# The pool branch and its half of z computed transposed, channels by frames

### What is the reference?

```python
mod = c @ w_ada[l] + b_ada[l]
shift, scale, gate = jnp.split(mod, 3, axis=-1)
h = rms_norm(x, norm_g[l]) * (1.0 + scale[:, None, :]) + shift[:, None, :]
proj = h @ w_in[l]                       # [q|k|v|u|z], 512 + 512 + 512 + 512 + 1024
...
a_out = chunk_attention(q, k, v, rel_bias[l])          # 8 heads of 64, 64-frame chunks, 8 chunks to the left
p_out = multiscale_pool(u, w_pool[l], pool_scale[l])   # trailing means over 2, 4, 8, 16 frames, minus the frame
y = jnp.concatenate([a_out, p_out], axis=-1) * jax.nn.silu(z)
x = x + gate[:, None, :] * (y @ w_out[l])
```

### What does the change do?

z1 is projected by 32 matmuls of 128 columns: the weights of the projection are loaded as weights, and hT is the moving data, so that z1 comes out with 128 channels on the partitions and frames along the bank, in four groups. The pool's matmuls swap their operands in the same way: u is the weight and the band matrix moves; of the band of the previous tile only the first 16 columns (frames) are multiplied, as the others are zero. VectorE's product of pool and z1 is written straight into the second half of yT. The turn of y, the copy after it and the transposing DMA handle 512 columns in place of 1024, and the last tile's turn of the pool half is gone. VectorE's wait for a free half of yb moves from the pool's product to attention's, and the output projection waits for the pool's product too.

```diff
@@ -142,7 +142,7 @@
         acc = late[:, 0:2048]
         gb_row = late[:, 2048:3072]
         yT = [late[:, 512 * i:512 * (i + 1)].bitcast(BF16) for i in range(NYT)]
-        yb = [late[:, 2048 + 512 * i:2560 + 512 * i].bitcast(BF16) for i in range(2)]
+        yb = [late[:, 2048 + 512 * i:2304 + 512 * i].bitcast(BF16) for i in range(2)]
         brow = xr[0]
         brow2 = late[:, 2048:3072]
         ng_bc = xr[1]
@@ -339,14 +339,8 @@
 
             def turn_y(j):
                 sp.wait_ge(S["yatt_set"], no(j))
-                sp.wait_ge(S["ypool_set"], no(j))
                 sp.wait_ge(S["out_mm"], 2 * (no(j) - NYT))
-                sp.dma_start_transpose(out=yT[j % NYT].rearrange("p (a b) -> p a b", b=128), in_=yb[j % 2]).then_inc(S["yT_in%d" % (j % 2)], 16)
-
-            def turn_pool(j):
-                sp.wait_ge(S["ypool_set"], no(j))
-                sp.wait_ge(S["out_mm"], 2 * (no(j) - NYT))
-                sp.dma_start_transpose(out=yT[j % NYT][:, 512:1024].rearrange("p (a b) -> p a b", b=128), in_=yb[j % 2][:, 512:1024]).then_inc(S["yT_in%d" % (j % 2)], 16)
+                sp.dma_start_transpose(out=yT[j % NYT][:, 0:512].rearrange("p (a b) -> p a b", b=128), in_=yb[j % 2]).then_inc(S["yT_in%d" % (j % 2)], 16)
 
             def store_half(j, n):
                 i = j - NHALO
@@ -382,7 +376,6 @@
                     turn_k(s)
                 if s - 1 < NT:
                     load_xr(s - 1)
-            turn_pool(LAST)
             store_half(LAST, 0)
             store_half(LAST, 1)
             sp.wait_ge(S["out_last0"], 16)
@@ -424,6 +417,15 @@
                     m = pe.matmul(bank[b][:, :], lhsT=hT[j % 3][:, kc, :], rhs=Wb[:, kc, n * 512:(n + 1) * 512], start=(kc == 0), stop=(kc == 7))
                 m.then_inc(S[done], 1)
                 held[b] = (reader, count)
+
+            def proj_zT(j, b):
+                take(b)
+                for c in range(4):
+                    for kc in range(8):
+                        w0 = 2560 + c * 128
+                        m = pe.matmul(bank[b][:, c * 128:(c + 1) * 128], lhsT=Wb[:, kc, w0:w0 + 128], rhs=hT[j % 3][:, kc, :], start=(kc == 0), stop=(kc == 7))
+                m.then_inc(S["z1_mm"], 1)
+                held[b] = ("z1_set", no(j))
 
             def turn_q(j):
                 pe.wait_ge(S["qn_set"], no(j))
@@ -450,14 +452,16 @@
             def conv(j):
                 if j == NHALO:
                     pe.wait_ge(S["band_in"], 16 * 4)
+
                 Acur, Aprv = (Ac0, Ap0) if j == NHALO else (Ac, Ap)
                 pe.wait_ge(S["u_set"], nu(j))
                 b = at("conv", j)
                 take(b)
                 for g in range(4):
                     gs = slice(g * 128, (g + 1) * 128)
-                    pe.matmul(bank[b][:, gs], lhsT=Acur[:, gs], rhs=ub[j % 3][:, gs], start=True, stop=False)
-                    m = pe.matmul(bank[b][:, gs], lhsT=Aprv[:, gs], rhs=ub[(j - 1) % 3][:, gs], start=False, stop=True)
+                    g16 = slice(g * 128, g * 128 + 16)
+                    pe.matmul(bank[b][:, gs], lhsT=ub[j % 3][:, gs], rhs=Acur[:, gs], start=True, stop=False)
+                    m = pe.matmul(bank[b][:, g16], lhsT=ub[(j - 1) % 3][:, gs], rhs=Aprv[:, g16], start=False, stop=True)
                 m.then_inc(S["conv_mm"], 1)
                 held[b] = ("ypool_set", no(j))
 
@@ -518,9 +522,8 @@
 
             def turn_y(j):
                 pe.wait_ge(S["yatt_set"], no(j))
-                pe.wait_ge(S["ypool_set"], no(j))
                 take(BYT)
-                for kc in range(8):
+                for kc in range(4):
                     t = pe.transpose(out=bank_bf[BYT][:, kc * 128:(kc + 1) * 128], in_=yb[j % 2][:, kc * 128:(kc + 1) * 128], identity=ident[:])
                 t.then_inc(S["y_turned"], 1)
                 held[BYT] = ("yT_set", no(j))
@@ -531,6 +534,8 @@
                     pe.wait_ge(S["yT_in%d" % (j % 2)], turned(j))
                 elif n == 0:
                     pe.wait_ge(S["yT_set"], no(j))
+                if n == 0:
+                    pe.wait_ge(S["ypool_set"], no(j))
                 take(b)
                 for kc in range(8):
                     if j == NHALO and n == 0:
@@ -549,7 +554,7 @@
             def outp_half(j, n, half):
                 b = out_bank(j, n)
                 if half == 1:
-                    pe.wait_ge(S["yT_in%d" % (j % 2)], turned(j))
+                    pe.wait_ge(S["ypool_set"], no(j))
                     pe.wait_ge(S["s_biased"], biased(j, 3))
                 else:
                     pe.wait_ge(S["yT_set"], no(TDMA))
@@ -654,7 +659,7 @@
                         pv(b, 3)
                     if b is not None and outs:
                         pv(b, 3)
-                    proj(j, 5, at("z1", j), "z1_mm", "z1_set", no(j))
+                    proj_zT(j, at("z1", j))
                     conv(j)
                 if b is not None:
                     pv(b, 4)
@@ -759,7 +764,7 @@
                 act.wait_ge(S["y_turned"], no(j))
                 if no(j) > NYT:
                     act.wait_ge(S["out_mm"], 2 * (no(j) - NYT))
-                act.activation(out=yT[j % NYT], in_=bank_bf[BYT][:, :], func=AF.Copy).then_inc(S["yT_set"], 1)
+                act.activation(out=yT[j % NYT][:, 0:512], in_=bank_bf[BYT][:, 0:512], func=AF.Copy).then_inc(S["yT_set"], 1)
 
             def copy_yT_last(j):
                 act.wait_ge(S["y_turned"], no(TDMA))
@@ -909,11 +914,9 @@
             def y_pool(j):
                 dve.wait_ge(S["conv_mm"], no(j))
                 dve.wait_ge(S["z1_set"], no(j))
-                if by_dma(j - 2):
-                    dve.wait_ge(S["yT_in%d" % (j % 2)], turned(j - 2))
-                elif no(j) > 2:
-                    dve.wait_ge(S["y_turned"], no(j) - 2)
-                dve.tensor_tensor(out=yb[j % 2][:, 512:1024], in0=bank[at("conv", j)][:, :], in1=sz[j % 2][:, 512:1024], op=ALU.mult).then_inc(S["ypool_set"], 1)
+                if no(j) > NYT:
+                    dve.wait_ge(S["out_mm"], 2 * (no(j) - NYT))
+                dve.tensor_tensor(out=yT[j % NYT][:, 512:1024], in0=bank[at("conv", j)][:, :], in1=sz[j % 2][:, 512:1024], op=ALU.mult).then_inc(S["ypool_set"], 1)
 
             def add_bias(j, u):
                 n = biased(j, u)
@@ -931,12 +934,16 @@
             def y_att(j):
                 ov = O[:].rearrange("p par (h e) -> p par h e", e=128)
                 szv = sz[j % 2][:, 0:512].rearrange("p (hh par d) -> p par hh d", par=2, d=64)
-                yv = yb[j % 2][:, 0:512].rearrange("p (hh par d) -> p par hh d", par=2, d=64)
+                yv = yb[j % 2].rearrange("p (hh par d) -> p par hh d", par=2, d=64)
                 raw = yraw[:].rearrange("p (par hh d) -> p par hh d", par=2, d=64)
                 dve.wait_ge(S["pv_mm"], unit(j, 4))
                 dve.wait_ge(S["z0_set"], no(j))
                 if no(j) > 1:
                     dve.wait_ge(S["yatt_set"], no(j) - 1)
+                if by_dma(j - 2):
+                    dve.wait_ge(S["yT_in%d" % (j % 2)], turned(j - 2))
+                elif no(j) > 2:
+                    dve.wait_ge(S["y_turned"], no(j) - 2)
                 dve.reciprocal(out=rden[:].unsqueeze(3), in_=ov[:, :, :, 64:65]).then_inc(S["den_r"], 1)
                 dve.tensor_tensor(out=raw, in0=ov[:, :, :, 0:64], in1=szv, op=ALU.mult).then_inc(S["on_set"], 1)
                 dve.wait_ge(S["den_r"], no(j))
```

### Where does the old version spend its time?

One profiled execution on the slowest core, in us unless ns is written; L12 is line 12 of the kernel. 1 busy time (PEld: TensorE's weight loads), 2 busy tenths in 40 slices (PEclk: granted clock), 3 DMA queues, 4 the chain that ended last, 5 costly groups with the idle time before them and its releaser, 6 DMA issues.

```text
span 722.2 us, 15931 instructions; the slowest of 8 cores (712.9 to 722.2 us)
## 1 busy us (share of the span) xinstructions
PE 626.2 (87%) x5100; PEld 317.6 (44%) x5184; DVE 499.6 (69%) x653; ACT 386.2 (53%) x666; POOL 225.7 (31%) x247
## 2 busy tenths in 40 slices
PE   0246777777898999999999999999999999999986
PEld 0012633443454445544445544445554444444443
DVE  4464377487666577777777777777777777777764
ACT  0125435446555566655566666555665666666552
POOL 1103243064423333333333333333333333333220
PEclk9757997989899999999999999999999999999998
DMA  8999668422444345555455555555556555434433
GB/s 235 276 319 300 211 204 268 141 64 106 154 132 118 88 108 137 139 142 135 128 144 137 133 146 136 126 142 139 140 126 151 134 132 133 103 103 104 104 88 110
DMA packets 112135, 107.14 MB, mean 148 GB/s; under 512 B 89395, under 2 KB 89907, under 8 KB 111926
## 3 DMA queue, kind: packets, MB, share of 16 engines
q1 hardware_dynamic: 107590, 89.86, 48.0%
q0 software_dynamic: 4464, 16.25, 5.5%
HBM read 68.21 MB, written 16.78 MB: 118 GB/s over the span
## 4 chain that ended last, share of the span: by engine, by line
PE 77%; DMA 7%; DVE 4%; issue 4%; ACT 3%; SPq 3%; POOL 2%; DVEq 0%; ACTq 0%; POOLq 0%
PE bank L424 44%; PE bank L538 15%; PE Sc L492 7%; PE O L515 7%; DMA sb_shared<-w_ada 2%; DMA sb_xt<-xo 2%; DMA sb_xt<-xh 2%; SPq L245 2%; POOL sb_rq L1138 1%; DVE sb_hb L853 1%; PE O L575 1%; PE bank L459 1%; PE bank L460 1%; ACT sb_shared L753 1%; PE bank L557 1%
## 5 line engine op out<-in xcount | busy, mean ns | idle before, releaser
L424 PE MATMUL bank<-sb_Wb,sb_hT 128*128 128x512 bf16 x1552 | 370.8, 388 | 21.8 <-ACT sb_Wb L774 4.8
L424 PEld LDWEIGHTS bank<-sb_Wb,sb_hT 128*128 128x128 bf16 x1608 | 149.7, 99 | 188.9 <-issue 34.3
L756 ACT ACTIVATE sb_shared<-sb_shared 128x1024 bf16<-128x1024 f32 x96 | 101.4, 1057 | 123.1 <-DVE sb_shared L929 122.7
L929 DVE TENSOR_TENSOR sb_shared<-Sc,sb_biasT 128x1024 f32<-128x1024 f32 x95 | 116.2, 1223 | 33.9 <-PE Sc L492 30.3
L538 PE MATMUL bank<-sb_Wob,sb_late 128*128 128x512 bf16 x468 | 115.1, 385 | 2.9 <-issue 0.7
L753 ACT ACTIVATE sb_shared<-Sc,sb_bcol 128x256 bf16<-128x256 f32 x252 | 98.5, 477 | 13.2 <-PE Sc L492 13.2
L1138 POOL TENSOR_TENSOR sb_rq<-sb_ssq,sb_mhalf 128x8 f32<-128x8 f32 x32 | 79.1, 2471 | 60.8 <-DVE sb_ssq L864 55.0
L907 DVE SCALAR_TENSOR_TENSOR sb_shared<-sb_shared,bank 128x512 f32<-128x512 f32 x64 | 43.8, 687 | 76.3 <-ACT sb_shared L733 76.2
L1154 POOL DMA_DIRECT2D out<-sb_xr x31 | 19.3, 623 | 189.0 <-DVE sb_xr L952 189.0
L515 PE MATMUL O<-sb_Vaug,sb_shared 128*128 128x65 bf16 x1280 | 68.1, 196 | 6.2 <-ACT sb_shared L756 3.6
L492 PE MATMUL Sc<-sb_qT,sb_kT 64*128 64x128 bf16 x1264 | 63.7, 221 | 9.5 <-DVE sb_shared L929 5.0
(11 more groups left out here) (82 smaller groups left out, 509.4 us busy)
## 6 DMA issues: line engine op xcount, KB each, us to landing
sb_xt<-xo SPq DMA_DIRECT2D x32, 512.0 KB, 4.2
sb_xr<-xo SPq DMA_DIRECT2D x32, 512.0 KB, 4.7
out<-sb_xr POOLq DMA_DIRECT2D x31, 512.0 KB, 3.4
sb_shared<-w_in SPq DMA_DIRECT2D x18, 512.0 KB, 12.3
sb_shared<-w_ada SPq DMA_DIRECT2D x16, 512.0 KB, 13.4
sb_xr<-w_ada SPq DMA_DIRECT2D x8, 512.0 KB, 6.5
sb_xr<-w_out SPq DMA_DIRECT2D x8, 512.0 KB, 4.3
sb_xt<-xh SPq DMA_DIRECT2D x4, 512.0 KB, 14.7
```

The source lines that it names most:

```text
L424: m = pe.matmul(bank[b][:, :], lhsT=hT[j % 3][:, kc, :], rhs=Wb[:, kc, n * 512:(n + 1) * 512], start=(kc == 0), stop=(kc == 7))
L756: act.activation(out=pT[n % NPT], in_=sbb[(biased(j, u) - 1) % 2], func=AF.Exp).then_inc(S["p_set"], 1)
L929: dve.tensor_tensor(out=sbb[(n - 1) % 2], in0=S_[:].rearrange("p a b -> p (a b)"), in1=biasT[:, u - 2, :], op=ALU.add).then_inc(S["s_biase ...
```

### What were the times without the change?

| | us |
|---|---|
| time, median of 3 runs (lowest to highest) | 721.39 (720.35 to 721.82) |
| time of the profiled execution | 723.68 |
| span of its slowest core (all: 712.9 to 722.2) | 722.2 |
| TensorE matmul busy (PE) | 626.2 (87%) |
| VectorE busy (DVE) | 499.6 (69%) |
| ScalarE busy (ACT) | 386.2 (53%) |
| GpSimd busy (POOL) | 225.7 (31%) |
| share of PE in the chain of waits that ended last | 77% |

### What did the forecast say?

The prediction took TensorE's matmul pace to bound the steady part; 0.7 us from z1 and pool plus 1.0 us from the early turn of y gave 1.7 us, so 719.7 us, between 716.5 and 723.5.

### What happened to the run time?

Run time stayed within half a per cent, down by 0.28%.

The changed kernel takes 719.56 us (median of 20 runs), the kernel before 721.57 us (median of 20); the ratio is 0.9972, with a 95% interval of 0.9960 to 0.9984, so it is faster by 2.0 us, between 1.2 and 2.9 us.

The account below looks back on a forecast made before the run.

Parts of the forecast that it names:

- TensorE is the limit and the DMA's relief is off the path: Steady part: TensorE, busy 99.04 of 100 us, sets the time; less DMA and VectorE's new write place don't count.
- Transposed z1 costs 0.07 us a tile: z1 projection: 32 matmuls at 56 ns take 1.79 us against 1.72, 2.2 us more over 32 tiles.
- The pool gives back 0.09 us a tile: Pool: four matmuls stay at 56 ns, four of 16 columns take at most 33 ns; 2.9 us less over 32 tiles.
- These two nearly cancel: 0.7 us: Transposed z1's cost of 2.2 us against the pool's saving of 2.9 us leaves 0.7 us in favour.
- The early turn of y is worth 1.0 us: Tiles 4 to 8: halved turn on TensorE (0.45 to 0.22 us) and ScalarE copy (1.02 to about 0.5) save 1.0 us together.
- A run of 32 loads and matmuls might not hold its pace: z1, strongest counter-case: 62 ns a pair, 0.26 us more a tile, end near 726 us; slower overall had chance 0.21.
- The last tile's DMA turn, which the change drops, was in time: End of kernel: it stays a chain of TensorE's matmuls, the last tile's DMA turn was in time; no term in the sum.

### Why was the prediction right?

The main cause: TensorE sets the pace, and the transposed pool needs less of it. With the pool's matmuls of the previous tile back at 128 columns the kernel took 723.16 us, against 719.50 us with 16 columns and 721.50 us before the change. So this one narrowing is worth about 3.7 us by the time, and 3.3 us on the trace from tile 8's pool to tile 35's. The narrow matmuls of z1 take half of it away (1.6 us), and the halved turn of y of tiles 4 to 8 adds 1.4 us.

- **TensorE is the limit and the DMA's relief is off the path: right.** TensorE was busy for 99.04 of 100 us in the steady part before and for 99.82 after. Halving the transposing DMA alone left the time at 721.77 us against 721.50 us, and the period of a tile (the distance from one tile's pool to the next) at 17.70 us. The new place of VectorE's product was not tried alone; the three effects summed below leave 0.1 us for it and all the rest.
- **Transposed z1 costs 0.07 us a tile: right, a little high.** It costs 0.06 us (1.78 us against 1.72). Taken back alone, with z1 in 8 wide matmuls, the kernel took 717.94 us, 1.6 us less. The prediction had 2.2 us, 0.07 us in each of 32 tiles; the trace shows 1.64 us, 0.06 us in each of the 27 periods from tile 8 on, where TensorE is the limit.
- **The pool gives back 0.09 us a tile: right direction, too small.** The prediction took the price of attention's 65-column matmul, 33 ns, as a bound for a 16-column one. Measured are (0.33 - 4 x 0.056) / 4 = 27 ns, so the pool saves 0.12 us a tile and 3.29 us from tile 8 on, where 2.9 us were forecast.
- **"These two nearly cancel: 0.7 us": the step that was mis-sized.** Net they give 3.29 - 1.64 = 1.65 us. It was a difference of two like terms, so the small errors of both, 0.4 us in the pool and 0.6 us in z1, more than doubled it.
- **The early turn of y is worth 1.0 us: near in size, but not where it was looked for.** The prediction spread the saving over all five turns, at a discount since those stages wait for VectorE and GpSimd too. Halved alone the turn gave 1.6 us by the medians (719.87 us against 721.50) and 1.38 us on the trace, 1.30 of it in the stages of tiles 9 and 10. There the next projection needs the bank that ScalarE is copying from, so both the turn on TensorE (0.22 us less) and the copy (0.42 us less, from 1.02 to 0.60 us) count in full. The row that the prediction was read from is the turn one stage earlier, where the projection follows without a wait; in the three stages up to that one the shorter turn made no stage shorter (73.0 us from tile 4's pool to tile 8's, with and without it). That 1.0 us came near is luck.
- **A run of 32 loads and matmuls might not hold its pace: it did.** 1.78 us over 32 are 56 ns each, the pace that the pool's eight had shown.
- **The last tile's DMA turn, which the change drops, was in time: right.** From the last tile's pool to the end the kernel takes 21.9 us before and 22.0 us after (medians of the eight cores), so its absence shortens nothing there.

The three effects add up: 3.29 - 1.64 + 1.38 = 3.03 us, against 2.93 us in the same stretch of the changed kernel. The time forecast, 719.7 us, lies 0.1 us from the measured 719.56 us, but that is closer than the steps were, and so partly luck: the forecast sum was 1.7 us, the trace's 2.9 us, and the times show 2.0 us with an interval of 1.2 to 2.9 us. The differences ahead of tile 8 are smaller than their spread: from tile 4's pool to tile 8's the cores take 71.6 to 74.6 us before and 72.6 to 74.3 us after.

The single changes are priced better by their stages than by their times. With the turn of y halved alone, and with z1 in wide matmuls, the end after the last pool took 21.2 us in place of 21.9 and 22.0; on core 0 the granted clock from 9 to 20 us after the last pool's start was 0.90 in both, against 0.80 before the change and 0.81 after it. Whether their other runs have these 0.7 us too is not known.

One small item stays open: in one stage, that of tile 21, each core of the changed kernel takes 17.88 us in place of 17.64. The kernels with the pool widened and with z1 in wide matmuls have it too (18.00 and 17.84 us), the kernel before has not, and neither have the ones with only the turn or only the DMA halved. With z1 in wide matmuls TensorE waits there 0.20 us for VectorE's bias addition; why VectorE is late was not tried.

### What carries over to other kernels?

Where one engine is full, cost a change by its instructions' start-to-start distance in the timeline, and give each term its own count of tiles, from the stages in which that engine is the limit. Turning a product around can pay through what it lets you skip: here the zeros of the previous tile's band became columns that need not be multiplied, at the small price of more weight loads. Work removed from set-up stages counts only where the next user of its buffer waits for it; find that stage by the wait in the timeline instead of multiplying by all stages.

### What did the runs show of the hardware?

A matmul with weights of its own took 56 ns of the engine's time at 128 columns, 33 ns at 65 and 27 ns at 16, at full granted clock: from 65 columns to 16 only 6 ns more are won. The Trainium skill, "TensorE: Matmul & The Clock Gate", section "Wait — 56ns, not 53.3ns?", states a start-to-start floor of about 25 ns however few the columns; the 27 ns of the 16-column matmuls agree.

The weight loads stayed hidden in a run of 32, 1.78 us for the 32 pairs. The same page of the Trainium skill, section "Back-to-back issue gap", gives about 81 ns for a pair of weight load and 128-column matmul, by which z1 would take 2.6 us, an estimate; the trace shows 56 ns, and the measurement decides.

The cores of one execution differ by far more than this change brings, and the difference arises before the steady part. The first pool matmul of cores 1 and 3 of the changed kernel, by its timeline:

```profile
130.59 0.22 PE L463 MATMUL bank<-sb_Ac,sb_ub 128*128 128x128 bf16 x1
...
139.34 0.22 PE L463 MATMUL bank<-sb_Ac,sb_ub 128*128 128x128 bf16 x1
```

They start 8.75 us apart, and their spans are 708.9 and 718.1 us, 9.2 us apart, while most of their tiles in the steady part take 17.63 to 17.65 us on both. So gains of 1 to 3 us were read here from the stages of the trace, and the medians of many runs only confirm them.
